# Layer 0 of a fused decoder trunk: look-ahead and order of weight splits from PA1 to the merge

### What does this kernel compute?

```python
gates = jax.nn.sigmoid(z[..., OFF_GATE:]).reshape(B, S, N_BRANCH, D)
y_a = spatial_gating(u, v, sgu_ln_g[l], sgu_ln_b[l], sgu_w_s[l], sgu_b_s[l]) @ w_pa[l]
y_b = multiscale_pool(p, pool_w[l], pool_scale[l]) @ w_pb[l]
y_c = conformer_conv(a, a_gate, conv_w[l], conv_b[l], conv_ln_g[l], conv_ln_b[l]) @ w_pc[l]
merged = gates[:, :, 0] * y_a + gates[:, :, 1] * y_b + gates[:, :, 2] * y_c
x = x + gt_m * (merged @ w_out[l])
h = rmsnorm(x, g_ffn[l]) * (1.0 + sc_f) + sh_f
```

### Which lines change?

Only layer 0 changes its order; the look-ahead is cut to 4 slots in PA1, POOL and T11. High parts of the slots of T21 and of the first of PC0 are copied before and after the variance root, and the matching low parts made before branch PB0 is taken up. The low part of merged half 0 is made after three slots past PC1, ahead of the rest of the look-ahead and of the branch of PC1; its high part is copied before the look-ahead of PC1 is finished. The last sum of `SC_F` of layer 1 goes from T20 to T21.

```diff
-        (0, (1, SC_M), ("PA0",)), (0, (1, SC_F), ("T20",)), (0, (0, GT_F), ("FU0", "FG1")), (0, (1, SH_F), ("FG3",)),
+        (0, (1, SC_M), ("PA0",)), (0, (1, SC_F), ("T21",)), (0, (0, GT_F), ("FU0", "FG1")), (0, (1, SH_F), ("FG3",)),
...
+AHEAD_FIRST = {"PA1": 4, "POOL": 4, "T11": 4}
...
-    return min(AHEAD[l][stage(b)], AHEAD_LAST.get(b, LEAD))
+    return min(AHEAD[l][stage(b)], AHEAD_LAST.get(b, LEAD), LEAD if l else AHEAD_FIRST.get(b, LEAD))
...
                 A(own(l, tmp_b, 0, CT), own(l, acc, 0, CT), ACT.Square).then_inc(*sq_ready.up(l))
+                if l == 0:
+                    high_parts(LAST[l, "PB1"] + 2)
                 o, n = span(l)
                 act.wait_ge(*var_done.at(l))
                 A(cstd[:, 0:n], bank(RESULT_BANK)[:, 0:n], ACT.Sqrt, bias=eps).then_inc(*cstd_ready.up(l))
                 passed_on("PB0")
+                if l == 0:
+                    high_parts(LAST[l, "PB1"] + 5)
 
                 act.wait_ge(*c_norm.at(l))
...
                 passed_on("PC0")
                 if not stacked(l, "PC1", W):
+                    high_parts(LAST[l, "PC1"] + 3)
+                    plain_hi(l, "m", 0)
                     passed_on("PC1")
-                    plain_hi(l, "m", 0)
...
                 V.tensor_tensor(a3, a3, three(cstd[:, 0:n], 1).to_broadcast([P, CT, n]), ALU.mult).then_inc(*c_norm.up(l))
+                if l == 0:
+                    feed(LAST[l, "PB1"] + 3)
                 branch(1, 0)
...
                 branch(2, 0)
                 after(l, "PC0")
+                if l == 0:
+                    feed(LAST[l, "PC1"] + 3)
+                plain_lo(l, "m", 0)
                 feed_block(l, "PC1")
-                if stacked(l, "PC1", W):
-                    plain_lo(l, "m", 0)
-                    branch(2, 1)
-                else:
-                    branch(2, 1)
-                    plain_lo(l, "m", 0)
+                branch(2, 1)
                 plain_lo(l, "m", 1)
```

### What did one profiled run look like?

One profiled execution on the slowest core, in us unless ns is written; L12 is line 12 of the kernel. 1 busy time (PEld: TensorE's weight loads), 2 busy tenths in 40 slices (PEclk: granted clock), 3 DMA queues, 4 the chain that ended last, 5 costly groups with the idle time before them and its releaser, 6 DMA issues.

```text
span 696.4 us, 8244 instructions; the slowest of 8 cores (687.5 to 696.4 us)
## 1 busy us (share of the span) xinstructions
PE 611.4 (88%) x3052; PEld 390.8 (56%) x3052; DVE 470.1 (68%) x955; ACT 310.5 (45%) x416; POOL 0.2 (0%) x4
## 2 busy tenths in 40 slices
PE   2659999989999788779999999599996999699974
PEld 0247777766676576557777877488733342233321
DVE  5254698999989969697656686779999823521201
ACT  1134543643363859536646582477422243132210
POOL 0000000000000000000000000000000000000000
PEclk9859999999999999998888888589997888688887
DMA  8999999999999998699999999999999899999994
GB/s 256 341 318 350 339 345 341 341 335 337 340 341 343 338 333 292 225 318 336 342 321 351 325 346 341 348 343 321 323 334 348 301 336 342 343 344 325 350 339 129
DMA packets 31995, 226.61 MB, mean 325 GB/s; under 512 B 3608, under 2 KB 3736, under 8 KB 4948
## 3 DMA queue, kind: packets, MB, share of 16 engines
q1 hardware_dynamic: 31956, 226.10, 96.4%
HBM read 225.82 MB, written 0.26 MB: 325 GB/s over the span
## 4 chain that ended last, share of the span: by engine, by line
PE 51%; DVE 25%; DMA 15%; ACT 4%; issue 3%; SPq 1%; DVEq 0%; ACTq 0%
DMA raw<-weights_in 15%; PE psum L1296 13%; DVE wlo L847 9%; PE psum L1306 8%; DVE conv L975 8%; PE psum L1307 7%; PE psum L1308 7%; PE psum L1372 3%; PE psum L1286 2%; PE psum L1298 2%; ACT whi L574 1%; PE psum L1426 1%; PE psum L1302 1%; PE psum L1303 1%; PE psum L1495 1%
## 5 line engine op out<-in xcount | busy, mean ns | idle before, releaser
L847 DVE TENSOR_TENSOR wlo<-raw,whi 128x1024 fp32r<-128x1024 f32 x184 | 218.5, 1218 | 47.5 <-ACT whi L574 47.0
L574 ACT CAST whi<-raw 128x1024 fp32r<-128x1024 f32 x184 | 185.5, 1050 | 135.9 <-DMA raw<-weights_in 114.1
L1306 PE MATMUL psum<-whi,h 128*128 128x512 f32 x256 | 113.6, 444 | 15.9 <-DVE wlo L847 13.5
L975 DVE SCALAR_TENSOR_TENSOR conv<-zc,col,conv 128x128 f32<-128x128 f32 (+1 forms) x480 | 115.5, 310 | 0.3
L1307 PE MATMUL psum<-whi,h 128*128 128x512 f32 x256 | 107.5, 420 | 0.0
L1308 PE MATMUL psum<-wlo,h 128*128 128x512 f32 x256 | 107.3, 419 | 0.0
L1372 PE MATMUL psum<-raw,cact 128*32 128x256 f32 x768 | 56.8, 434 | 22.0 <-DMA raw<-weights_in 13.1
L1306 PEld LDWEIGHTS psum<-whi,h 128*128 128x128 f32 x256 | 53.1, 207 | 37.3 <-issue 21.7
L1307 PEld LDWEIGHTS psum<-whi,h 128*128 128x128 f32 x256 | 53.3, 208 | 12.4 <-issue 2.2
L1308 PEld LDWEIGHTS psum<-wlo,h 128*128 128x128 f32 x256 | 53.2, 208 | 11.7
L584 ACT COPY half<-psum 64x512 f32<-64x512 f32 x37 | 21.3, 576 | 65.3 <-PE psum L1296 63.0
(11 more groups left out here) (222 smaller groups left out, 711.4 us busy)
## 6 DMA issues: line engine op xcount, KB each, us to landing
raw<-weights_in SPq DMA_DIRECT2D x211, 1024.0 KB, 16.9
ws_t<-ws_in SPq DMA_DIRECT2D x2, 512.0 KB, 22.0
raw<-weights_in SPq DMA_DIRECT2D x2, 512.0 KB, 26.1
fix<-fixed_in SPq DMA_DIRECT2D x1, 704.0 KB, 29.7
x_w<-x_in SPq DMA_DIRECT2D x1, 512.0 KB, 12.0
col<-cols_in SPq DMA_DIRECT2D x1, 336.0 KB, 13.0
x_e<-x_in SPq DMA_DIRECT2D x1, 256.0 KB, 13.0
ws_t<-ws_in SPq DMA_DIRECT2D x1, 256.0 KB, 32.0
```

Source lines behind the costliest of these rows:

```text
L574: nc.scalar.copy(hi_slot(s), raw_slot(s)).then_inc(*hi_done.up(s))
L847: V.tensor_tensor(lo_slot(s), raw_slot(s), hi_slot(s).bitcast(f32), ALU.subtract).then_inc(*lo_done.up(s))
L975: i = V.scalar_tensor_tensor(out=a, in0=zs, scalar=w, in1=a, op0=ALU.mult, op1=ALU.add)
L1306: pe.matmul(to, hi, w_hi, start=start, stop=False)
```

### What were the times without the change?

| what | us |
|---|---|
| time, median of 3 runs (lowest, highest) | 697.57 (695.23, 713.45) |
| the profiled execution's own time | 698.93 |
| its span, slowest core | 696.4 |
| span of the 8 cores | 687.5 to 696.4 |
| TensorE busy | 611.4 (88%) |
| VectorE busy | 470.1 (68%) |
| ScalarE busy | 310.5 (45%) |
| the 16 DMA engines, weight queue | 96.4% of the span |

### What did the forecast say?

It took the weight stream as the bound, losing 9.0 us from 260 to 300 us. TensorE waits of 3.9 + 3.3 = 7.2 us, about half counted (3.5 us), gave 694.0 us, range 689 to 700 us.

### What happened to the run time?

Change in run time: -0.3%.

The kernel after takes 696.08 us against 697.98 us for the kernel before, medians of 20 runs each; the ratio is 0.997 with a 95% interval of 0.9959 to 0.9981, so about 2.1 us less (0.003 x 697.98).

What follows compares the result with a forecast made beforehand.

Steps and rivals of the forecast that it cites:

- The weight stream bounds the kernel here, and it loses 9.0 us while TensorE is late: From 260 to 300 us the weight stream falls below 338 GB/s, losing 9.0 us, as its queue waits for TensorE.
- most of what is recovered there reaches the end: From 300 us the stream is at 338 GB/s again, so what is recovered before should reach the kernel's end.
- The look-ahead of 4 puts fewer low parts ahead of the po low parts; the stream is full there, so I count nothing: Ahead of the po low parts, about two low parts of 1.2 us less; counted as nothing, the stream being full.
- The prediction's strongest case for a slowdown: Copies delay the conv norm, fewer slots starve T20 and PB0 by 3.0 + 2.4 us, nothing gained: about 703 us, under 2%.
- T21's waits of 3.9 us should mostly go: With T21's high parts between the norm steps, TensorE's 3.9 us of waits for T21's low parts should mostly go.
- Most of the 3.3 us ahead of OUT0: Moving merged half 0 up could give back most of TensorE's 3.3 us "issue" wait ahead of OUT0.
- I take about half of 7.2 us: Of 7.2 us of TensorE waits, about 3.5 us gained, as work enters the norm chain and weight low parts share the path.
- the sum of `SC_F` as work that enters the chain of the convolution's norm: The SC_F sum, with copies of 1.05 us each, moves into the norm chain; a reason to count only about half.

### Why was the prediction right in direction and in its range, and where it was wrong?

Main cause of the outcome: the two reorderings and the moved sum are worth 6.6 us together (without the shorter look-ahead the kernel took 0.9905 of the time before), and the look-ahead of 4 slots takes back about 4.5 us of that (0.997 less 0.9905 is 0.0065, times 698 us), which leaves about 2.1 us. The predicted 694.0 us lay 2.1 us below the measured 696.08 us, inside 689 to 700 us, but that it came out so near is luck: two errors had opposite signs, a gain taken as 3.5 us that was 6.6 us, and a cost of about 4.5 us taken as nothing.

- "The weight stream bounds the kernel here, and it loses 9.0 us while TensorE is late": right. Over the 8 cores the stream ran at 285.6 GB/s from 260 to 310 us before, 302.3 after and 335.1 without the shorter look-ahead. Against 338 GB/s the loss is 7.8, 5.3 and 0.4 us. The regained 2.5 and 7.3 us stand beside measured gains of 2.1 and 6.6 us, so most of what is recovered there reaches the end, as forecast. The same sum gives 3.6 us for the move of merged half 0 alone (3.2 us measured), 3.2 us for T21's parts alone (2.0 us) and 1.6 us lost for the look-ahead alone (2.0 us).
- "The look-ahead of 4 puts fewer low parts ahead of the po low parts; the stream is full there, so I count nothing": this is the step that failed. Alone it made the kernel slower, ratio 1.0028, about 2.0 us. When ScalarE turned to POOL's result it had not made the copies of T20's first two slots, and then waited 3.63 us for the transposes in T11 without copying; VectorE ran dry for 4.67 us, TensorE waited 5.1 us for low parts in T20 (core 3; 1.0 us before, in T20 and PB0) and T21 started 2.5 us later (mean of the cores). That the stream was full at 225 us did not make the delay free: with the short look-ahead alone the 8 cores read 275.0 GB/s from 260 to 310 us against 285.6 before. That the raw units TensorE released late are the ones missing later is the reading of this, not traced unit by unit.
- The prediction's strongest case for a slowdown named this starvation, 3.0 + 2.4 us in T20 and PB0 (no row was given for the 3.0), but only together with no gain at all. The waits came in T20, as named, with 5.3 us in the whole change (core 3) and none of them in PB0; the gains came as well.
- "T21's waits of 3.9 us should mostly go": right, and worth 2.0 us alone (ratio 0.9971). T21 ended 6.5 us earlier, of which 3.2 us were left at the end of PC1; 1.9 us turned into a wait for the convolution's low part and 1.4 us into one for weight low parts.
- "Most of the 3.3 us ahead of OUT0": right in full. The move of merged half 0 alone cut that gap to 0.1 us and gave 3.2 us (ratio 0.9954).
- "I take about half of 7.2 us": mis-sized. Without the shorter look-ahead 6.6 us came. The prediction counted the sum of `SC_F` as work that enters the chain of the convolution's norm; moved from T20 to T21 it leaves the stretch ahead of the conv mean. It took a wait of 1.9 us off TensorE there and brought T21 forward by 2.1 us; its worth in time was not resolved (ratio 0.999, interval 0.9965 to 1.0015).
- A reading of the two traces alone misled here. After the whole change PC1 ended no earlier than before (280.2 and 279.4 us), which looked as if T21's parts gave nothing; alone they gave 3.2 us there, and the look-ahead had taken it: without the shorter look-ahead PC1 ended at 275.2 us.

The look-ahead costs 2.0 us alone and about 4.5 us in the whole change; T21 starts 2.5 us later by it alone and 4.8 us later in the whole change. One reason is seen: the moved sum brings T21 forward by 2.1 us with the long look-ahead and by 0.4 us with the short one. Which of the three entries carries the cost was not tried. By the code, POOL's entry decides whether T20's first two slots are copied before ScalarE turns to POOL's result, and these are the copies that were missing.

The Trainium skill, "Perfetto Trace Analysis", section "Optimization Strategy", says to find the gaps on the engine that matters and then what releases them. That agrees for the holes that were chosen (4.63 us ahead of T21's low part, 3.3 us ahead of OUT0), and the missed step was to ask the same of a place that had no gap yet.

### What carries over to other kernels?

When a bundle of reorderings moves the time little, price each part alone and leave each out once: here one part of four took back two thirds of what the others gave, and in the whole kernel's trace its hole of 4.03 us was plain, but what it cost later on showed only as gains that seemed missing. Shortening a look-ahead is not free because the stream is full at that moment; ask what the in-order engine that makes the copies waits for next, and whether the engine behind it has enough to last through that wait (here 3.6 us against slots of 1.2 us each). With a ring of buffers, look for the price of a late consumer also where the stream runs short later: here the hole stood at 228 us and the stream ran short from 270 us (a reading of the traces; no unit was followed from one to the other).

### What did the runs show of the hardware?

TensorE's granted clock fell in some cases right behind a short hole, which makes the next block slower too; the prediction had no term for it. In the kernel after, core 3 waited 1.58 us ahead of PC0, and this is how its products started:

```profile
264.63 0.47 PE L1312 MATMUL psum<-whi,cv 128*128 128x512 f32 x1 [1.58 <-DVE cv L1189]
264.93 0.40 PE L1313 MATMUL psum<-whi,cv 128*128 128x512 f32 x1
265.17 0.54 PE L1314 MATMUL psum<-wlo,cv 128*128 128x512 f32 x1
265.50 0.63 PE L1312 MATMUL psum<-whi,cv 128*128 128x512 f32 x1
265.93 0.63 PE L1313 MATMUL psum<-whi,cv 128*128 128x512 f32 x1
```

The first products start 0.24 to 0.33 us apart, the last two shown 0.43 us (0.23 us is usual in the stretches at full clock): the clock is at its lower level, 1.2 GHz, and the 10 us around have a mean granted clock of 0.76. The length of the hole does not settle it. In that same execution all 8 cores had a hole of 1.58 to 1.61 us ahead of PC0; from 262 to 270 us cores 0, 2, 4 and 6 then had a granted clock of 1.00, and cores 1, 3, 5 and 7 one of 0.69 to 0.79. Without the shorter look-ahead, core 3 had a hole of 1.61 us there and a granted clock of 1.00 behind it. What decides between the two stays open. Nor did the clock decide the outcome: the look-ahead's cost is there in the stretch before, at the start of T21, on all 8 cores (256.5 to 258.3 us in the kernel after, 250.9 to 253.4 us without the shorter look-ahead). The Trainium skill, "TensorE: Matmul & The Clock Gate", section "Wait — 56ns, not 53.3ns?", has 426.7 ns from start to start for 512 columns at 1.2 GHz and 215.7 ns at 2.4 GHz; this trace agrees with the first (0.43 us) and shows 0.23 us for the second.
